# First stage of a decoder layer: each step's high and low products taken in turn over five token tiles, and one filler product fewer

## What was changed

In each of the first six steps the products are ordered by kind and not by tile. The step's wait is cut in three: the high parts of features and weights ahead of the first five products, the low part of the weights ahead of the next five, and the low part of the features ahead of the last five. All of `near_step`'s matmuls are still made, with the same operands, into the same banks. `FILL` goes from 2 to 1.

```diff
-FILL, FILL_COLS = 2, 288
+FILL, FILL_COLS = 1, 288
...
             for k in range(FIRST_TURNS):
-                pe.wait_ge(xf_lo, k + 1)
+                whi, wlo = rows(V1 + k // 4, k % 4)
+                pe.wait_ge(xf_hi, k + 1)
+                pe.wait_ge(*((w_hi, 1), (first_hi, 1), (w_hi, 2), (w_hi, 2), (w_hi, 3), (w_hi, 3))[k])
+                for t in range(NEAR):
+                    pe.matmul(bank[t][:, :], near(t)[0][:, k, :], whi, start=k == 0, stop=False)
                 pe.wait_ge(*((w_lo_v, 1), (first_lo, 1), (w_lo_v, 2), (w_lo_v, 2), (w_lo_v, 3), (w_lo_v, 3))[k])
                 for t in range(NEAR):
-                    ins = near_step(k, t)
+                    pe.matmul(bank[t][:, :], near(t)[0][:, k, :], wlo, start=False, stop=False)
+                pe.wait_ge(xf_lo, k + 1)
+                for t in range(NEAR):
+                    ins = pe.matmul(bank[t][:, :], near(t)[1][:, k, :], whi, start=False, stop=False)
                 if k == 3:
                     ins.then_inc(w_used, 1)
```

## The program it belongs to

```python
h = rmsnorm(x, g_mix)                      # x: (1, 1024, 1024) float32
proj = einsum('bsd,de->bse', h, w_in)      # q, k, v of four attentions, and two gates
...                                        # dilated and sliding-window attention
x = x + einsum(merged, w_out)
x = x + cross_attention(rmsnorm(x), rmsnorm(mem))
x = x + relu(rmsnorm(x) @ w_1)**2 @ w_2
return rmsnorm(x, g_final)
```

## Where the time went without the edit

| | before |
|---|---|
| median of 3 runs | 410.15 us (409.87 to 448.55) |
| time of the profiled execution | 410.68 us |
| its span on the slowest core (core 1) | 408.9 us |
| TensorE matmuls busy | 398.7 us (98%) |
| VectorE busy | 317.7 us (78%) |
| ScalarE busy | 267.9 us (66%) |
| TensorE on the chain that ended last | 81% |
| VectorE, DMA, ScalarE on that chain | 9%, 6%, 2% |

### One profiled run, no edit

The page is one execution under the profiler, slowest core; times in us unless marked ns, Lnnn a source line. Parts: engine busy times, 40 slices in busy tenths (PEclk is TensorE's granted clock), DMA queues, the critical chain, the costliest instruction groups (busy, mean ns, idle before and its releaser), DMA issues.

```text
span 408.9 us, 5845 instructions; the slowest of 8 cores (407.3 to 408.9 us)
## 1 busy us (share of the span) xinstructions
PE 398.7 (98%) x2291; PEld 331.9 (81%) x2291; DVE 317.7 (78%) x453; ACT 267.9 (66%) x358; POOL 3.0 (1%) x7
## 2 busy tenths in 40 slices
PE   8899999999999999999999999999999999999994
PEld 5788888987777777777799898999988788888873
DVE  2698867469987847799863889875389999998895
ACT  3683714267556494977792857886568787778772
POOL 0020000000000000000000000000000000000000
PEclk9999999999999999999999999999999999999999
DMA  7979640069993936876699999998649999999931
GB/s 174 326 265 325 198 123 0 2 180 319 335 327 115 262 123 198 200 208 205 208 262 324 330 321 289 326 275 293 197 156 277 303 324 346 335 337 345 336 131 51
DMA packets 17051, 98.64 MB, mean 241 GB/s; under 512 B 2304, under 2 KB 3584, under 8 KB 6144
## 3 DMA queue, kind: packets, MB, share of 16 engines
q1 hardware_dynamic: 16592, 97.55, 75.8%
q10 hardware_dynamic: 432, 0.73, 0.7%
HBM read 97.74 MB, written 0.52 MB: 240 GB/s over the span
## 4 chain that ended last, share of the span: by engine, by line
PE 81%; DVE 9%; DMA 6%; ACT 2%; issue 1%; SPq 0%; DVEq 0%; ACTq 0%
PE bank L1181 22%; PE bank L1183 21%; PE bank L1182 21%; DVE w_lo L737 6%; DMA raw<-in_weights 6%; PE bank L1169 5%; PE bank L1461 2%; PE bank L1463 2%; PE bank L1462 2%; PE bank L1387 1%; PE bank L1561 1%; PE bank L1541 1%; ACT w_hi L379 1%; PE bank L1414 1%; PE bank L1326 1%
## 5 line engine op out<-in xcount | busy, mean ns | idle before, releaser
L737 DVE TENSOR_TENSOR w_lo<-raw,w_hi 128x1024 fp32r<-128x1024 f32 x168 | 197.0, 1221 | 39.8 <-ACT w_hi L379 38.7
L379 ACT ACTIVATE w_hi<-raw 128x1024 fp32r<-128x1024 f32 x168 | 168.0, 1054 | 36.6 <-PE bank L1183 19.9
L1181 PE MATMUL bank<-w_hi,own_hi 128*128 128x512 f32 x208 | 83.7, 402 | 0.4 <-DVE hid L1104 0.3
L1183 PE MATMUL bank<-w_hi,own_lo 128*128 128x512 f32 x208 | 81.3, 391 | 0.0
L1182 PE MATMUL bank<-w_lo,own_hi 128*128 128x512 f32 x208 | 81.1, 390 | 0.0
L1181 PEld LDWEIGHTS bank<-w_hi,own_hi 128*128 128x128 f32 x208 | 39.1, 188 | 10.0 <-issue 1.2
L1183 PEld LDWEIGHTS bank<-w_hi,own_lo 128*128 128x128 f32 x208 | 39.0, 188 | 8.5
L1182 PEld LDWEIGHTS bank<-w_lo,own_hi 128*128 128x128 f32 x208 | 39.2, 188 | 7.2
L1181 PE MATMUL bank<-w_hi,act_hi 128*128 128x512 f32 (+1 forms) x120 | 43.4, 362 | 1.1 <-DVE w_lo L729 1.1
L1183 PE MATMUL bank<-w_hi,act_lo 128*128 128x512 f32 (+1 forms) x120 | 42.5, 354 | 0.0
L1182 PE MATMUL bank<-w_lo,act_hi 128*128 128x512 f32 (+1 forms) x120 | 42.4, 354 | 0.0
(11 more groups left out here) (196 smaller groups left out, 588.6 us busy)
## 6 DMA issues: line engine op xcount, KB each, us to landing
raw<-in_weights SPq DMA_DIRECT2D x84, 1024.0 KB, 9.6
x_feat<-in_x_turned SPq DMA_DIRECT2D x8, 320.0 KB, 11.1
gates<-in_gate_bias SPq DMA_DIRECT2D x1, 1024.0 KB, 10.6
raw<-in_weights SPq DMA_DIRECT2D x1, 768.0 KB, 9.8
past_raw<-in_x_turned SPq DMA_DIRECT2D x1, 512.0 KB, 14.3
gain<-in_g_mem SPq DMA_DIRECT2D x1, 512.0 KB, 10.4
gain<-in_g_cross SPq DMA_DIRECT2D x1, 512.0 KB, 12.1
mem_tile<-in_mem SPq DMA_DIRECT2D x1, 512.0 KB, 12.1
```

Source lines behind the costliest of these rows:

```text
L379: act.activation(w_hi_t[c % W_RING][:, cols], raw[RAW_SLOT[c]][:, cols], ACT.Copy).then_inc(w_hi, 1)
L737: dve.tensor_tensor(w_lo_t[c % W_RING][:, cols], raw[RAW_SLOT[c]][:, cols], w_hi_t[c % W_RING][:, cols].bitcast(F32), ALU.subtract).then_i ...
L1181: pe.matmul(dst, hi, whi, start=first, stop=False)
L1183: return pe.matmul(dst, lo, whi, start=False, stop=last)
```

## Expected

The prediction took step 1 to be bound by the landing of a piece of weights, not by the step before. Its sum was 410.15 - 0.73 = 409.4 us, with a range of 408.8 to 410.3 us.

## On the chip

About level: a run takes 0.22% less time than it did.

| | before | after |
|---|---|---|
| median of 11 runs each | 410.32 us | 409.21 us |
| ratio after to before | | 0.9978, interval 0.9969 to 0.9987 |
| time of the profiled execution | 410.68 us | 409.77 us |
| its span on the slowest core | 408.9 us (core 1) | 407.9 us (core 7) |
| mean of the eight cores' spans | 407.91 us | 407.05 us |

The change makes the kernel faster by 0.22%, or 0.9 us (410.32 x 0.0022), with an interval from 0.5 to 1.3 us.

The account below looks back on a forecast made before the run.

Parts of the forecast that it names:

- step 1 can start on the high part: First stage, step 1: its five high products need only the high part, beginning at about 12.65 us instead of 13.38, 0.73 us earlier.
- later stages let the gain through: Behind the first stage: VectorE's 4.64 us piece and the 15.14 us load move along; up to 0.2 us may be lost.
- a filler fewer is worth nothing: Ahead of step 0: the dropped filler and step 0's earlier start save up to 0.6 us that only lengthens the landing wait.
- TensorE is held once: Where the change acts: TensorE works step 0 without a gap, then stands 1.09 us for the second piece's low part.
- An earlier start of step 0: Step 0: starting earlier, counted with the dropped filler as up to 0.6 us, was worth nothing because step 1 awaits a landing.
- The sum of 0.73 us: Whole kernel: the only gain credited was step 1's earlier start, 410.15 - 0.73 = 409.4 us.
- The way to a slower end: Before step 1: a longer stand lowers TensorE's clock, fifteen products take 0.46 us each, adding 3.5 us, about 413 us.

## Review

### Why the prediction was right in its time and wrong in two of its steps

**The main cause.** The gain comes from waiting for the high and the low part apart at the two steps that follow a landing; about half of it appears only because one of the two fillers goes too. With the same order and the same single filler, but one wait for both low parts ahead of each step, the kernel took 0.9999 of the time before (interval 0.9990 to 1.0008); with the waits apart it took 0.9978 (0.9969 to 0.9987), and with the waits apart in the first two steps alone 0.9984 (0.9975 to 0.9994). In the mean span of the cores whose granted clock was at least 0.99, over all executions, the version with the undivided wait gained 0.09 us (0.02 to 0.16) and the one with two divided steps 0.58 us (0.51 to 0.66). VectorE's making of the low part, 0.69 us behind the end of ScalarE's high part, is no longer on the way between a landing and TensorE.

**Right: step 1 can start on the high part, 0.73 us earlier.** The forecast was a start 0.13 us behind the high part. On the core that still stands for its second piece after the change, the high part is done at 12.59 us and step 1 starts at 12.74 us; a wait for the low part would have held it to 13.31 + 0.14 = 13.45 us. That is 0.71 us. The five high products then took until 13.9 us, longer than the low part needed.

**Right: later stages let the gain through.** The start of the token sums, the first product behind the first stage's common part, moved by 0.84 us in the mean of the eight cores, and the spans by 0.86 us; some 0.2 us of this is how the weights happened to land in the two executions. Over many executions the version with the waits apart in two steps, worked out at 0.63 us in the first stage, gained 0.58 us in the spans. The load that takes 15 us close to the end of the chain starts behind VectorE's pieces, which came 0.94 us earlier on the slowest core after than on the slowest core before. The Trainium skill (Perfetto Trace Analysis, Optimization Strategy) tells to find the gaps of the limiting engine, to see which semaphore ends each, and to let what it depends on start sooner. This gap, ended by the low part of the weights, is found in this way, and the trace agrees that what ended it set the start of step 1: freed from it, the step began 0.71 us sooner.

**Wrong: a filler fewer is worth nothing.** The prediction held that the filler only lengthens a wait. That is so for the filler alone: 1.0001 (0.9992 to 1.001), with TensorE standing 0.73 us for the low part where it had filled. But once the waits are apart, the filler's end is what step 0 waits for: with two fillers it started behind them on all sixteen cores profiled, 0.11 us or more after the high part would have let it. Waits apart with two fillers measured 0.9992 twice, with intervals from 0.9980 to 1.0004; with one filler 0.9978. Those intervals overlap, but the mean spans of the cores with a granted clock of at least 0.99 are finer: with two fillers they are 0.27 us shorter than before (0.18 to 0.36), with one, and the waits apart in the first two steps alone, 0.58 us (0.51 to 0.66). Worked out from the warming and landing times of 64 profiled cores it is 0.31 and 0.63 us. So the filler brings about half of the gain, and only together with the waits. The term that the prediction put at nothing is worth some 0.3 us.

**Wrong: one core was read for eight.** The prediction said that TensorE is held once, ahead of step 1, because it read core 1 alone, where it stood 1.09 us. Three cores (1, 3, 4) stood ahead of step 1, three others (0, 2, 7) stood 0.24 us ahead of step 0 behind two fillers, and two (5, 6) didn't stand at all. An earlier start of step 0, called worthless, is what cores 0, 2 and 7 gain from. The sum of 0.73 us came out near the measured 0.9 us because both kinds of core gain about the same: VectorE's 0.69 us is saved ahead of one step or of the other, provided that the fillers don't take its place. That is in part luck. The sum credits all 0.73 us to the wait, which with both fillers left in is worth only 0.27 us; that the number still fits is owed to the filler that the prediction held to be worthless.

**The way to a slower end didn't come.** It was that a longer stand lowers TensorE's clock. After the change one core stood 1.03 us ahead of step 1, and its next five products took 1.23 us until the second five (12.74 to 13.97 us), about 0.23 us each after the first, at a granted clock of 1.00. Without any filler a core stood 1.52 us ahead of step 0; the granted clock from 9 to 12 us was 1.00 too, and the fifteen products of that step took 3.50 us, 0.23 us each.

### What to carry to other kernels

Where a product is a sum of terms whose operands become ready at different times, and the operands have only just landed, order the terms by readiness over all output tiles, with a wait of their own for each; it pays only at the steps that follow a landing (two of six here), and only in the size of the work that leaves the path (0.69 us). Filler work that hid in such a wait becomes the limit once the wait is gone, so change both together and measure both alone. Read such a wait on every core before costing it: which of two landings is late differed from core to core.

### What the runs showed of the hardware

The same twelve warming passes (two for each of the six warming products), from the same start at 1.40 us, ended at very different times. The starts of TensorE's weight loads, one for each pass, show why. Core 6 after:

```profile
3.81 0.34 PEld L1205 LDWEIGHTS bank<-zeros 128*128 128x128 f32 x1 [0.41 <-issue]
4.55 0.27 PEld L1205 LDWEIGHTS bank<-zeros 128*128 128x128 f32 x1 [0.41 <-issue]
5.01 0.19 PEld L1205 LDWEIGHTS bank<-zeros 128*128 128x128 f32 x1 [0.19 <-issue]
5.38 0.19 PEld L1205 LDWEIGHTS bank<-zeros 128*128 128x128 f32 x1 [0.18 <-issue]
5.76 0.19 PEld L1205 LDWEIGHTS bank<-zeros 128*128 128x128 f32 x1 [0.19 <-issue]
```

and core 5 of the same execution:

```profile
6.04 0.34 PEld L1205 LDWEIGHTS bank<-zeros 128*128 128x128 f32 x1 [0.41 <-issue]
6.79 0.34 PEld L1205 LDWEIGHTS bank<-zeros 128*128 128x128 f32 x1 [0.41 <-issue]
7.54 0.24 PEld L1205 LDWEIGHTS bank<-zeros 128*128 128x128 f32 x1 [0.41 <-issue]
7.96 0.19 PEld L1205 LDWEIGHTS bank<-zeros 128*128 128x128 f32 x1 [0.19 <-issue]
```

The distance is 0.75 us at first and about 0.38 us later, half of it, as between the two levels of 1.2 and 2.4 GHz. On core 6 it has changed by 5.01 us, on core 5 only after 7.54 us, some 3 us later, and the first filler started at 7.64 us on core 6 and at 9.09 us on core 5. The granted clock in the profile's windows reads 1.00 in these stretches on both cores, so the distances tell more here than that column. The Trainium skill (TensorE: Matmul & The Clock Gate, the part on the clock gate) says that warming costs a time and not a number of matmuls. The trace agrees that it isn't a number: the distance changed after six weight loads on core 6 and after ten on core 5, and the same twelve passes ended 1.45 us apart. But the time wasn't the same either: with the same start the change came some 3 us apart, so neither can be counted on here.

The landing of the first piece of weights also varied: ScalarE took it up between 5.96 and 8.97 us over the 64 profiled cores, and the second piece between 10.39 and 12.42 us.
